# Experts picked more than once get gather tiles of their own for u as well as v, and the list of experts is made before the gathers

## The chip, the cores and the metric

The kernel runs on the 8 NeuronCores of one Trainium2 chip as one program, each core on its own 32 of 256 tokens, with no traffic between cores. The metric is the time of one launch, which is that of the slowest core, in microseconds (us). One execution is also profiled; its trace has all eight cores, and the profile's page is that of the slowest.

## The reference, cut to what matters

One encoder layer in float32: 256 tokens, width 2048. The last part, whose order and gathers are changed, is a mixture of 16,384 one-row experts:

```python
def peer(x, w_q, sub_keys, u, v):                    # 8 heads, 128 x 128 experts, 16 picks a head
    q = (x @ w_q).reshape(bsz, s, PEER_HEADS, 2, PEER_DKEY // 2)
    sc = jnp.einsum('bshpk,hpnk->bshpn', q, sub_keys)
    val, idx = lax.top_k(sc, kk)                     # top 16 of 128 keys, for each half
    cand = val[..., 0, :, None] + val[..., 1, None, :]
    top_val, top_pos = lax.top_k(cand.reshape(...), kk)
    expert = ...                                     # row key * 128 + column key
    gate = jax.nn.softmax(top_val, axis=-1)
    ...
    hid = jnp.einsum('td,ted->te', xt, u[et])        # each pick reads a row of u, 2048 wide
    w = gt * jax.nn.gelu(hid, approximate=False)
    return jnp.einsum('te,ted->td', w, v[et])        # and a row of v
```

A core has 32 tokens x 8 heads x 16 picks = 4096 picks. A row of u or v is 8 KB.

## The kernel before, in words

Everything a core multiplies comes from HBM as tiles of 128 rows x 8 KB (1 MB): about 180 weight tiles in one stream (`STREAM`), issued by SyncE (line 409), then the picked rows of u and v, gathered by GpSimd with indirect DMAs. Before the stream, small tables are loaded, among them two `decay_up` tiles of 17 partitions each.

Weight tiles go through a ring of nine slots (`weight_ring`); SyncE issues the tile at position p when TensorE (PE) has used the one at p - 9. PE takes them in stream order, and `after[AT[m, k]]` names small work that PE does behind tile k of matrix m. At the end of the stream stand `wq` (16 tiles, the queries of the experts), `pg` (16 tiles, the gate of the side input) and `ple` (2 tiles).

**Choice of the experts.** Behind `pg` tile 0, `pq_turned` transposes the queries; behind tile 1, `key_scores` multiplies them with the keys. VectorE (DVE) then takes the top sixteen (`best16`: five instructions for each of four lists, and again for two lists of sums; each waits for the one before it and is followed by a nop), and writes `expert_index` (line 1358, semaphore `experts_ready`). 128 partitions x 32 columns hold the picks: partition 32c + t is head group c and token t, column r a pick.

**The u phase.** GpSimd gathers 32 tiles of u (line 446), one for each column of `expert_index`, all 128 rows of each. Eight buffers (`U_RING`) take turns: gather n waits until DVE has used tile n - 8. DVE multiplies each tile with the tokens and sums (`hidden_of`, line 1486).

**The list for v.** Between these, PE and DVE find each distinct expert once: `code_picks` writes 0/1 tables of row and column key of each pick (lines 1386, 1387), `count_experts` (PE) makes a 128 x 128 table of counts, `hold_experts`, `rank_experts` and `split_ranks` number the experts that are held, `look_up` and `take_ranks` bring the number back to each pick (line 1413), and `list_experts` and `take_list` write `expert_index_once`, where distinct expert number i stands in tile i % 32. On PE this work stands behind `pg` tiles 12 to 15 and `ple` tile 1. Unused places hold an index past the table, and with `bounds_check` their row is not read.

**The v phase.** GpSimd gathers 32 tiles of v by that list (line 464); thirteen buffers (`V_RING`) take turns. At the end of the u phase `expert_weights` takes the gelu, and `place_weights` (PE, in the trace `decay_logs,decays` of 690 us) moves each pick's weight to its expert's place. PE then multiplies each v tile with the weights (`rows_used`). A layer norm and the store follow.

## Time and profile before

| | us |
|---|---|
| median of 3 runs | 784.15 (780.68 to 786.59) |
| the profiled execution's own time | 783.9 |
| its span on the slowest core (core 5), first to last instruction | 782.0 |
| spans of the 8 cores | 773.3 to 782.0 |

Some 1.9 us of the profiled execution lie outside the span. Instructions are timed from the start of the span; a line such as L1486 is line 1486 of the kernel. A wait of an engine is named by what ended it. The DMA share is the busy share of a core's 16 DMA engines, so that one engine at work is 0.06.

### The profile page before, as it was taken

How to read it: one execution, taken by the hardware profiler on the slowest of the kernel's cores; microseconds unless marked ns; L12 is line 12 of the kernel's file. 1: busy time of each engine (PE TensorE's matmuls, PEld its weight loads, DVE VectorE, ACT ScalarE, POOL GpSimd, SP SyncE). 2: the span in 40 equal slices, each digit the busy share in tenths (PEclk: the TensorE clock that was granted, in tenths of full speed). 3: DMA queues.
4: the chain of work that ended last, by engine and by line, in shares of the span. 5: the costliest groups of instructions: out<-in, count | busy, mean ns of one | idle time of the engine just before them, and what ended most of it. 6: DMA issues, size and time to landing. Idle time of an engine off the chain costs nothing.

```text
span 782.0 us, 7059 instructions; the slowest of 8 cores (773.3 to 782.0 us)
## 1 busy us (share of the span) xinstructions
PE 520.6 (67%) x3067; PEld 236.9 (30%) x3067; DVE 186.3 (24%) x347; ACT 66.4 (8%) x110; POOL 105.2 (13%) x103
## 2 busy tenths in 40 slices
PE   2888887887988877789665665856565170067665
PEld 2445454444765632222100101101033070061000
DVE  5217000003111001000000001002867997720001
ACT  2154000000020011010000000001020000010000
POOL 0000300000000000000000000000052476945400
PEclk9858898979999799988755555666576555558556
DMA  8999999999999999999999999999999999999992
GB/s 254 333 337 336 333 334 336 337 337 337 338 333 331 334 339 339 334 334 337 331 337 339 337 335 339 334 336 337 339 319 334 330 324 334 336 337 336 327 336 86
DMA packets 36498, 255.20 MB, mean 326 GB/s; under 512 B 4657, under 2 KB 4913, under 8 KB 5811
## 3 DMA queue, kind: packets, MB, share of 16 engines
q1 hardware_dynamic: 26996, 189.89, 72.4%
q0 software_dynamic: 9472, 64.86, 24.8%
q8 instruction: 24, 0.39, 0.2%
q14 instruction: 6, 0.05, 0.0%
HBM read 258.14 MB, written 0.26 MB: 330 GB/s over the span
## 4 chain that ended last, share of the span: by engine, by line
DMA 63%; PE 22%; DVE 9%; issue 2%; ACT 2%; POOL 1%; DVEq 0%; SPq 0%; POOLq 0%; ACTq 0%
DMA weight_ring<-w_in 28%; PE psum L473 21%; DMA weight_ring<-peer_u,expert_index 8%; DMA x_normed<-peer_v,expert_index_once 7%; DMA weight_ring<-w_out 7%; DMA weight_ring<-peer_wq 3%; DMA weight_ring<-w_proj_a 3%; DMA weight_ring<-w_ple_gate 3%; DMA weight_ring<-w_proj_b 3%; DVE weight_ring L1486 2%; POOL weight_ring L446 1%; DMA x_normed<-x_in 1%; DVE h_features L1413 1%; DVE decays L1443 1%; PE psum L489 1%
## 5 line engine op out<-in xcount | busy, mean ns | idle before, releaser
L473 PE MATMUL psum<-h_features,weight_ring 128*128 128x160 f32 (+2 forms) x576 | 121.8, 390 | 22.7 <-DMA weight_ring<-w_in 22.7
L473 PEld LDWEIGHTS psum<-h_features,weight_ring 128*128 128x128 f32 (+1 forms) x576 | 102.9, 211 | 49.7 <-DMA weight_ring<-w_in 30.0
L473 PE MATMUL psum<-weight_ring,transposed_a 128*32 128x512 f32 x384 | 77.6, 901 | 46.6 <-DMA weight_ring<-w_ple_gate 20.5
L473 PE MATMUL psum<-weight_ring,h_features 128*32 128x512 f32 (+1 forms) x640 | 71.2, 562 | 20.3 <-DMA weight_ring<-w_in 20.2
L473 PE MATMUL psum<-decay_logs,decays 128*128 128x32 f32 (+2 forms) x160 | 31.1, 390 | 66.0 <-DVE decay_logs L1478 48.5
L1486 DVE SCALAR_TENSOR_TENSOR weight_ring<-weight_ring,x_normed 128x2048 f32<-128x2048 f32 x24 | 54.7, 2289 | 13.0 <-DMA weight_ring<-peer_u,expert_index 12.8
L473 PEld LDWEIGHTS psum<-decay_logs,decays 128*128 128x128 f32 (+1 forms) x160 | 30.7, 295 | 69.4 <-issue 50.3
L473 PE MATMUL psum<-weight_ring,decay_logs 128*32 128x256 f32 (+1 forms) x192 | 46.1, 507 | 8.1 <-DMA weight_ring<-w_in 8.1
L446 POOL DMA_INDIRECT x_normed<-peer_u,expert_index x4 | 6.1, 1537 | 321.9 <-DVE expert_index L1358 321.1
L473 PE MATMUL psum<-weight_ring,expert_weight_sel 128*32 128x512 f32 x168 | 33.4, 902 | 17.6 <-DMA weight_ring<-peer_v,expert_index_once 13.3
L446 POOL DMA_INDIRECT weight_ring<-peer_u,expert_index x24 | 38.0, 1583 | 35.9 <-DVE weight_ring L1486 31.0
L473 PE MATMUL psum<-weight_ring,transposed_b 128*32 128x512 f32 x128 | 29.6, 1026 | 17.7 <-DMA weight_ring<-w_out 16.9
L473 PEld LDWEIGHTS psum<-weight_ring,transposed_a 128*32 128x32 f32 x384 | 9.6, 130 | 99.8 <-DMA weight_ring<-w_ple_gate 33.6
L473 PEld LDWEIGHTS psum<-weight_ring,h_features 128*32 128x32 f32 x640 | 17.8, 119 | 59.0 <-DMA weight_ring<-w_in 37.5
L464 POOL DMA_INDIRECT weight_ring<-peer_v,expert_index_once x21 | 27.4, 1305 | 25.9 <-PE psum L473 21.3
L473 PEld LDWEIGHTS psum<-weight_ring,decay_logs 128*32 128x32 f32 (+1 forms) x192 | 15.1, 146 | 41.8 <-issue 30.5
L1168 DVE TENSOR_SCALAR keys_by_feature<-psum,vector_table 128x256 f32<-128x256 f32 (+1 forms) x8 | 2.9, 427 | 81.2 <-PE psum L473 81.2
L473 PE MATMUL psum<-weight_ring,na_out_t 128*32 128x512 f32 x64 | 15.5, 1060 | 10.1 <-DMA weight_ring<-w_proj_a 10.1
L433 POOL DMA_DIRECT2D x_normed<-keys x1 | 0.5, 538 | 156.4 <-PE psum L473 156.4
L473 PE MATMUL psum<-weight_ring,decays 128*32 128x512 f32 x128 | 16.3, 598 | 5.2 <-DMA weight_ring<-w_in 5.2
L473 PEld LDWEIGHTS psum<-weight_ring,expert_weight_sel 128*32 128x32 f32 x168 | 4.6, 133 | 43.9 <-DMA weight_ring<-peer_v,expert_index_once 33.1
L1501 DVE SCALAR_TENSOR_TENSOR folded_sum<-residual,psum 128x512 f32<-128x512 f32 x1 | 0.7, 687 | 70.2 <-PE psum L473 70.2
(245 smaller groups left out, 383.5 us busy)
## 6 DMA issues: line engine op xcount, KB each, us to landing
weight_ring<-w_in SPq DMA_DIRECT2D x104, 1024.0 KB, 24.3
weight_ring<-w_proj_b SPq DMA_DIRECT2D x16, 1024.0 KB, 25.4
weight_ring<-w_out SPq DMA_DIRECT2D x16, 1024.0 KB, 25.8
weight_ring<-peer_wq SPq DMA_DIRECT2D x16, 1024.0 KB, 25.5
weight_ring<-w_ple_gate SPq DMA_DIRECT2D x16, 1024.0 KB, 26.0
weight_ring<-w_proj_a SPq DMA_DIRECT2D x8, 1024.0 KB, 26.3
x_normed<-x_in SPq DMA_DIRECT2D x4, 512.0 KB, 7.4
weight_ring<-w_ple SPq DMA_DIRECT2D x2, 1024.0 KB
```

The lines of the kernel that those rows point to most:

```text
L433: pool.dma_start(key_t, keys).then_inc(keys_landed, 16)
L446: pool.indirect_dma_start(out=rows_slot(n), out_offset=None, in_=peer_u, in_offset=bass.IndirectOffsetOnAxis(ap=experts[:, g:g + 1], axis= ...
L464: pool.indirect_dma_start(out=rows_slot(n), out_offset=None, in_=peer_v, in_offset=bass.IndirectOffsetOnAxis(ap=experts_v[:, g:g + 1], axi ...
L473: return pe.matmul(dst, lhs, rhs, start=start, stop=stop, skip_group_check=True)
L489: ins = pe.transpose(bank(c // 2, c % 2 * T + tt * P, c % 2 * T + (tt + 1) * P), xn[:, a:a + P], ident)
L1168: ins = dve.tensor_scalar(dst[:, fb * step:fb * step + tokens], bank(fb // 2, o, o + tokens), column(at + fb), None, ALU.add)
L1413: ins = dve.scalar_tensor_tensor(out=looked[:, at % 16 * P:(at % 16 + 1) * P], in0=bank(1 + n % 3, t * P, (t + 1) * P), scalar=1.0, in1=co ...
L1443: ins = dve.tensor_tensor(by_token(place_of, P)[:, t], along(iota_all, P)[:, t], spread_by(line_p, P)[:, t], ALU.is_equal)
L1486: dve.scalar_tensor_tensor(out=rows_slot(g), in0=rows_slot(g), scalar=1.0, in1=rows, op0=ALU.mult, op1=ALU.mult, accum_out=hidden[:, g:g + ...
L1501: ins = dve.scalar_tensor_tensor(out=cur[:], in0=rest[:], scalar=1.0, in1=bank(LIGHT_BANK["y"]), op0=ALU.mult, op1=ALU.add, accum_out=smal ...
```

## The change

1. `expert_index_once` is now used for **both** tables. An expert picked once stays in its pick's own column (its column group turned by the column's number, with the matrix `K_TURN`), and the places of picks that share an expert are marked as not to be read. The experts picked more than once stand in four more tiles (`SHARED`), so u and v have 36 gathers each. Tile 0 (`WHOLE`) is gathered whole from `expert_index`, and its picks are left out of the count.
2. For the shared tiles of u, PE transposes the rows and multiplies them with all 32 tokens (`turn_shared`, `score_shared`, `sum_shared`), with ScalarE (ACT) copying between; DVE's `hidden_of` handles the other 32. `place_weights` is gone: the weights of own tiles are spread by one DVE instruction, those of shared tiles by another.
3. `pq_turned` and `key_scores` stand behind the last `wq` tile; the five steps of `best16` are taken across the lists in turn; tables that don't depend on the picks are written earlier; the 0/1 tables are compared in bf16 and lie with the token innermost.
4. The chain from `turn_picks` to the new `turn_once` stands on PE behind `pg` tile 7, in one piece, and on DVE ahead of all of `hidden_of`. u gather 1 and all later ones wait for `once_ready`.

```diff
+SHARED = 4
+WHOLE = 1
+CHAIN_AFTER = 7
+ALL_TILES = SLOTS + SHARED
+U_ROWS = _rows_order(16, 3)      # 36 tiles of u: a shared one at places 16, 19, 22, 25
+V_ROWS = _rows_order(20, 2)
...
             pool.wait_ge(experts_ready, 1)
-            for n in range(2 * SLOTS):
-                g = n % SLOTS
-                if n < SLOTS:
-                    if n == 1:
-                        pool.wait_ge(picks_coded, 1)
-                    elif 2 <= n < U_RING:
-                        pool.wait_ge(tile_used, GATHERS + n - 2 - RING + 1)
-                    elif n >= U_RING:
-                        pool.wait_ge(hidden_done, n - U_RING + 1)
+            def index_of(r):
+                return experts[:, r:r + 1] if r < WHOLE else experts_once[:, r:r + 1]
+            for n, r in enumerate(U_ROWS):
+                if n == 1:
+                    pool.wait_ge(rows_coded, 1)
+                if n == WHOLE:
                     pool.wait_ge(once_ready, 1)
+                if r == SLOTS:
+                    pool.wait_ge(shared_ready, 1)
+                if 2 <= n < U_RING:
+                    pool.wait_ge(tile_used, GATHERS + n - 2 - RING + 1)
+                elif n >= U_RING:
+                    wait_u_done(n - U_RING)     # hidden_done, or shared_turned for a shared tile
+                pool.indirect_dma_start(
+                    out=rows_slot(n), out_offset=None, in_=peer_u,
+                    in_offset=bass.IndirectOffsetOnAxis(ap=index_of(r), axis=0),
+                    bounds_check=NKEYS * NKEYS - 1, oob_is_err=False,
+                ).then_inc(gathered[rows_place(n)], 16)
...
-            after[AT["pg", 0]].append(pq_turned)
-            after[AT["pg", 1]].append(key_scores)
-            after[AT["pg", 12]].append(count_experts)
-            after[AT["pg", 13]].append(turn_picks)
-            after[AT["pg", 14]].append(rank_experts)
-            after[AT["pg", 15]].append(look_up)
-            after[AT["ple", 1]] += [last_gains, list_experts]
+            after[AT["wq", KC - 1]] += [pq_turned, key_scores]
+            after[AT["pg", CHAIN_AFTER]] += [turn_picks, count_experts, rank_experts, look_up, turn_once]
+            after[AT["ple", 1]] += [list_shared, hidden_of_shared, last_gains]
...
-                dve.tensor_tensor(by_token(row_of, P), along(iota_all, P), spread_by(row_p, P), ALU.is_equal)
-                dve.tensor_tensor(by_token(col_of, P), along(iota_all, P), spread_by(col_p, P),
-                                  ALU.is_equal).then_inc(picks_coded, 1)
+                for n, coded, done in ((0, row_of, rows_coded), (1, col_of, picks_coded)):
+                    x = pick_b[:, n * OWN:(n + 1) * OWN].unsqueeze(1).to_broadcast([P, P, OWN])
+                    dve.tensor_tensor(coded.rearrange("p (v t) -> p v t", t=OWN), values_b.rearrange("p (v t) -> p v t", t=OWN),
+                                      x, ALU.is_equal).then_inc(done, 1)
...
-                line.step(dve.tensor_scalar(held, bank(0, 0, P), 1.0, None, ALU.min))
+                line.step(dve.tensor_scalar(held, bank(0, 0, P), 1.5, None, ALU.is_ge))
...
             code_picks()
+            hold_experts()
+            split_ranks()
+            for n in range(OWN // 4):
+                take_ranks(n)
+            list_once()
```

GpSimd's queue at the start of the gathers, with what each waits for. Before:

```order
L433 DMA x_normed<-keys 128x2048 [waits short_done]
L446 DMA x_normed<-peer_u,expert_index 128x2048 [waits experts_ready]
L446 DMA h_features<-peer_u,expert_index 128x2048 [waits picks_coded]
L446 DMA weight_ring<-peer_u,expert_index 128x2048 [waits tile_used] x6
L446 DMA x_normed<-peer_u,expert_index 128x2048 [waits hidden_done]
```

After:

```order
L461 DMA x_normed<-keys 128x2048 [waits short_done]
L486 DMA x_normed<-peer_u,expert_index 128x2048 [waits experts_ready]
L486 DMA h_features<-peer_u,expert_index_once 128x2048 [waits experts_once_ready,pick_rows_coded]
L486 DMA weight_ring<-peer_u,expert_index_once 128x2048 [waits tile_used] x6
L486 DMA x_normed<-peer_u,expert_index_once 128x2048 [waits hidden_done]
```

Every gather behind the first now stands behind the list of experts (`experts_once_ready`), which before only v waited for.

PE from the fourth last `pg` tile before, where counting, turning and ranking stand one behind each tile (`decay_logs,decays` is `count_experts`, `rank_tables,decays` is `turn_picks`):

```order
L473 MATMUL psum<-weight_ring,transposed_a 32x512 x3
L473 MATMUL psum<-decay_logs,decays 128x128 [waits picks_coded]
L473 MATMUL psum<-decay_logs,decays 128x128 x31
L473 MATMUL psum<-weight_ring,transposed_a 32x512 [waits tile_landed_5]
L473 MATMUL psum<-weight_ring,transposed_a 32x512 x3
L473 MATMUL psum<-rank_tables,decays 128x128 x12
```

PE behind `pg` tile 7 after, the end of the piece (`rank_tables,keys_by_feature` is `look_up`, `picks_by_token,constants` is `turn_once`):

```order
L513 MATMUL psum<-rank_tables 128x128
L513 MATMUL psum<-rank_tables,keys_by_feature 128x128 [waits picks_taken,ranks_split]
L513 MATMUL psum<-rank_tables,keys_by_feature 128x128 x23
...
L513 MATMUL psum<-picks_by_token,constants 128x64 [waits once_coded]
L513 MATMUL psum<-weight_ring,transposed_a 32x512 [waits tile_landed_0]
L513 MATMUL psum<-weight_ring,transposed_a 32x512 x3
```

The whole chain has moved ahead of the last eight `pg` tiles, and these now wait for `once_coded`.

## Rows read from the trace of the kernel before

**Rows 1.** The page: span, DMA share and GB/s in 40 slices, queues.

```profile
span 782.0 us, 7059 instructions; the slowest of 8 cores (773.3 to 782.0 us)
DMA  8999999999999999999999999999999999999992
...
DMA packets 36498, 255.20 MB, mean 326 GB/s; under 512 B 4657, under 2 KB 4913, under 8 KB 5811
...
q0 software_dynamic: 9472, 64.86, 24.8%
```

**Rows 2.** Stretches of core 5: us, busy us (instructions) by engine, PEclk, DMA share, GB/s.

```profile
300.00:400.00 100.00, 76.75 (x484) 22.10 (x482) 3.02 (x6) 4.06 (x7) 0.00 (x0) 0.81 1.00 335
...
580.00:590.00 10.00, 5.91 (x49) 2.55 (x50) 3.23 (x7) 5.70 (x11) 5.99 (x5) 0.89 0.99 312
...
620.00:640.00 20.00, 11.99 (x56) 11.99 (x57) 19.87 (x17) 0.21 (x1) 15.20 (x7) 0.50 0.97 319
```

**Rows 3.** The same view of the last DMA work of core 5.

```profile
764.00:766.00 2.00, 0.98 (x12) 0.04 (x6) 0.00 (x0) 0.00 (x0) 0.00 (x0) 0.50 0.84 324
766.00:768.00 2.00, 1.90 (x8) 0.17 (x8) 0.00 (x0) 0.00 (x0) 0.00 (x0) 0.50 0.18 74
768.00:770.00 2.00, 1.82 (x8) 0.20 (x8) 0.00 (x0) 0.00 (x0) 0.00 (x0) 0.50 0.07 29
...
772.00:774.00 2.00, 1.25 (x12) 0.16 (x8) 0.00 (x0) 0.00 (x0) 0.00 (x0) 0.97 0.06 25
```

**Rows 4.** The chain that ended last, at its end: start us, us, what.

```profile
690.41 13.85 PE psum L473 x64
...
742.99 31.34 DMA x_normed<-peer_v,expert_index_once
...
774.37 1.11 PE psum L473 x8
```

**Rows 5.** The same view of core 3, its last DMA work.

```profile
770.00:772.00 2.00, 1.07 (x8) 0.16 (x8) 0.00 (x0) 0.00 (x0) 0.00 (x0) 1.00 0.07 29
```

**Rows 6.** DMA issues: tile, engine, count, KB each, median us to landing.

```profile
weight_ring<-w_ple_gate SPq DMA_DIRECT2D x16, 1024.0 KB, 26.0
...
weight_ring<-decay_up SPq DMA_DIRECT2D x2, 68.0 KB
```

**Rows 7.** Spans and granted clock of three cores.

```profile
core 2: 773.3 us, clock 0.725
core 3: 780.4 us, clock 0.709
...
core 5: 782.0 us, clock 0.727
```

**Rows 8.** Timeline of core 5, choice of experts: start us, us, engine, line, operation, count.

```profile
535.81 1.12 PE L603 MATMUL psum<-constants,folded_tmp 128*128 128x128 f32 x4
...
541.11 0.29 DVE L1318 MAX8 h_features<-h_features 128x8 f32<-128x128 f32 x1 [54.11 <-ACT h_features L932]
...
549.96 0.75 DVE L1335 TENSOR_TENSOR h_features<-h_features 128x256 f32<-128x256 f32 x2
...
554.59 1.93 PE L473 MATMUL psum<-weight_ring,transposed_a 128*32 128x512 f32 x8 [0.60 <-DMA weight_ring<-w_ple_gate]
...
562.73 0.19 DVE L1358 SCALAR_TENSOR_TENSOR expert_index<-h_features 128x32 uint32<-128x32 f32 x1
...
568.59 4.42 DVE L1387 TENSOR_TENSOR decay_logs<-constants,picks_by_token 128x4096 bf16<-128x4096 f32 x1
...
574.55 3.38 PE L473 MATMUL psum<-decay_logs,decays 128*128 128x128 bf16 x32
```

**Rows 9.** Groups by line: count | busy us, mean ns | idle before.

```profile
L1486 DVE SCALAR_TENSOR_TENSOR weight_ring<-weight_ring,x_normed 128x2048 f32<-128x2048 f32 x24 | 54.7, 2289 | 13.0 <-DMA weight_ring<-peer_u,expert_index 12.8
...
L1413 DVE SCALAR_TENSOR_TENSOR h_features<-psum,decay_logs 128x128 f32<-128x128 f32 x32 | 7.1, 286 | 0.0
...
L1065 ACT ACTIVATE keys_by_feature<-psum 128x512 bf16<-128x512 f32 x8 | 4.1, 608 | 22.5 <-PE psum L473 22.5
...
L603 PE MATMUL psum<-constants,folded_tmp 128*128 128x128 f32 x8 | 2.2, 434 | 3.5 <-DVE folded_tmp L1265 3.5
...
L446 POOL DMA_INDIRECT weight_ring<-peer_u,expert_index x24 | 38.0, 1583 | 35.9 <-DVE weight_ring L1486 31.0
```

More of the change, by code:

```diff
@@ L110, with _rows_order @@
 V_RING = U_RING + (RING - ROWS_RING) + 2
+SHARED = 4
+WHOLE = 1
+CHAIN_AFTER = 7
+ALL_TILES = SLOTS + SHARED
+def _rows_order(first, every):
+    order = list(range(SLOTS))
+    for k in range(SHARED):
+        order.insert(first + every * k, SLOTS + k)
+    return order
+U_ROWS = _rows_order(16, 3)
+V_ROWS = _rows_order(20, 2)
 LIGHT = SPREAD + LATE + ("y",)
@@ new lines, in score_shared @@
+            def score_shared(j):
+                k, q = j // 4, j % 4
+                pe.wait_ge(shared_taken, j + 1)
+                if q == 0 and k >= 2:
+                    pe.wait_ge(shared_summed, k - 1)
+                for c in range(FOLD):
+                    a = (j % 4 * FOLD + c) * P
+                    ins = mm(bank(6 + k % 2, 0, P, OWN * c, OWN * (c + 1)), blocks_of(t_a)(c)(4 * q + c),
+                             shared_t[:, a:a + P], q == 0, q == 3)
+                ins.then_inc(shared_scored, 1)
@@ new lines, in sum_shared, with hidden_of_shared @@
+            def sum_shared(k):
+                pe.wait_ge(shared_summed, k + 1)
+                mm(bank(4, k * OWN, (k + 1) * OWN), tmp[:, k * P:(k + 1) * P], token, True,
+                   True).then_inc(shared_hidden, 1)
+            def hidden_of_shared():
+                wait_light_taken(pe, "pg")
+                wait_short_taken(pe, f"rows{FOLD - 1}")
+                wait_short_taken(pe, "pq_t")
+                wait_short_taken(pe, "key_scores")
+                pe.wait_ge(lookup_taken, OWN // 4)
+                for j in range(4 * SHARED + 2):
+                    if j < 4 * SHARED:
+                        turn_shared(j)
+                    if j >= 2:
+                        score_shared(j - 2)
+                    if j >= 6 and (j - 2) % 4 == 1:
+                        sum_shared((j - 2) // 4 - 1)
+                sum_shared(SHARED - 1)
@@ L1324, in _ @@
+            dve.tensor_copy(values_b.rearrange("p (v t) -> p v t", t=OWN), iota_all.unsqueeze(2).to_broadcast([P, P, OWN]))
+            dve.tensor_copy(ident_b, ident)
+            dve.tensor_scalar(above, iota_all, const[:, K_PART:K_PART + 1], None, ALU.is_gt)
+            dve.tensor_reduce(small[:, 27:28], token[:, 0:WHOLE], AX.X, ALU.add)
             wait_short_taken(dve, "key_scores")
             dve.nop(nofuse=True)
-            for q in range(4):
-                a, b = q * NKEYS, (q + 1) * NKEYS
-                k = slice(q * TOPK, (q + 1) * TOPK)
-                best16(scores[:, a:b], score_rest[:, a:b], top_v[:, k], top_i[:, k])
+            keys_of = [slice(q * NKEYS, (q + 1) * NKEYS) for q in range(4)]
@@ L1330, in _ @@
+            top_of = [slice(q * TOPK, (q + 1) * TOPK) for q in range(4)]
+            best16([(scores[:, a], score_rest[:, a], top_v[:, k], top_i[:, k]) for a, k in zip(keys_of, top_of)])
             dve.tensor_copy(top_f, top_i[:])
@@ L1336, in _ @@
             top.step(ins)
-            for hh in range(2):
-                s, k = slice(hh * square, (hh + 1) * square), slice(hh * TOPK, (hh + 1) * TOPK)
-                best16(pairs[:, s], pair_rest[:, s], pair_v[:, k], pair_p[:, k])
+            pairs_of = [slice(hh * square, (hh + 1) * square) for hh in range(2)]
+            best16([(pairs[:, a], pair_rest[:, a], pair_v[:, k], pair_p[:, k]) for a, k in zip(pairs_of, top_of)])
             for hh in range(2):
@@ L1399, in split_ranks @@
                 dve.wait_ge(ranked, 1)
[L1400 removed]
+                line.step(dve.scalar_tensor_tensor(out=rank_f[:], in0=bank(0, 2 * P, 3 * P), scalar=1.0, in1=held, op0=ALU.add,
+                                                   op1=ALU.mult))
+                line.step(dve.scalar_tensor_tensor(out=rank_u[:, 0:P], in0=rank_f[:], scalar=SHARED * P + 0.5, in1=rank_f[:],
+                                                   op0=ALU.is_lt, op1=ALU.mult))
                 dve.tensor_scalar(rank_u[:, P:2 * P], rank_u[:, 0:P], SLOTS - 1, None, ALU.bitwise_and)
```

252 lines of the change are left out of this document (158 added, 94 removed).

## The prediction

> **What bounds the kernel now.** I read the 40 slices of the page first. The DMA share is 9 in every slice but the first and last [rows 1], at 335 GB/s in the middle [rows 2], while no compute engine is full. So bytes set the time, and two questions remain: how many are saved, and whether the DMA engines are kept fed in the new order.
>
> The end of the kernel shows a third. All sixteen DMA engines work until about 766 us; then the share is 0.07 and 0.06 until 774 us, which is one engine of sixteen, at 25 to 29 GB/s [rows 3]. The last v tile waits for it (the chain ends in a DMA to 774.4 us, then PE, then the norm) [rows 4]. Core 3 shows the same at 770 to 772 us [rows 5]. One engine is thus some 8 us behind the others. At 25 GB/s a row of 8 KB takes it 0.31 us, so it is 8 / 0.31 = 25 rows behind. While all sixteen share 335 GB/s, a row takes an engine 8192 x 16 / 335,000 = 0.39 us. A likely source is the loads of `decay_up`, 2 x 68 KB = 17 rows' worth on few partitions early on [rows 6]; if they all went to one engine, it never caught up, since none was idle since.
>
> **What is saved.** Queue 0 moved 64.86 MB [rows 1]. Keys, bias and `p_own` are 1.05 + 0.33 + 0.03 of them and u is 4096 x 8192 B = 33.55 MB, so v is 29.90 MB, 3649 rows: core 5 has 447 picks that repeat an expert. The picks can also be drawn from the reference's inputs; they give the same 3649, and for the changed kernel 3160 experts picked once outside tile 0, 393 shared, and 128 rows of tile 0: 3681 rows for each table. u loses 415 rows and v gains 32 (tile 0 repeats some). Net 383 rows = 3.14 MB; at 335 GB/s that is **9.4 us**. For core 3, 3672 rows give 9.6 us; cores 0, 2 and 7 save more and are below already (core 2 at 773.3 us [rows 7]). Wider constants add 64 KB, 0.2 us. A place that is skipped isn't quite free: packets under 512 B are counted [rows 1], and with eight more gathers and some 1,400 more skips I add 0.3 us, between 0 and 1.
>
> **What the late engine makes of it.** The 128 places of a tile fall on sixteen engines, eight each. Before, u was read whole, and in v the empty places were spread by the list, so each engine had 256 + 228 rows. Now an empty place is wherever a repeated pick stood. An engine has 36 x 8 = 288 places in a table, 20% of them empty; by chance alone that scatters by the root of 288 x 0.2 x 0.8, about 7 rows, and since u and v use one list, by 14 rows together, 4.2 us at 0.31 us. The late engine saves 24 rows on average, but 24 give or take 14. The time is that of the slowest core: two cores are close (782.0 and 780.4 [rows 7]), and on any core another engine with two scatters too many (28 rows, 8.7 us) becomes as late as this one. For the worst of these I take 3.3 us off the gain, between 0 and 9. The late engine's rows also go a little faster when others have run dry (0.31 against 0.39 us), perhaps 0.4 us.
>
> The Trainium skill says in DMA: Bandwidth & Descriptors, section The descriptor swizzle, which partitions each engine writes in a transfer of 128: partitions 0 to 3 and 32 to 35 for engine 0; and its section on why a DMA increments by 16 says that 17 partitions all go to one engine, the lowest. By these pages engine 0 is the late one, and the picks give it 235 rows a table on core 5 and 240 on core 3 against a mean of 230. Letting sixteen engines of these loads share the rate, as an estimate, ends core 5 7.6 us and core 3 4.2 us sooner, the rest below both: 778.1 us for the launch. No view here names an engine, so the trace can't show that part.
>
> **Choice of experts ends sooner, but all gathers but one wait for more.** PE turned the queries at 535.8 us and DVE began at 541.1 us [rows 8], 5.3 us. Turning now starts behind `wq`'s last tile, about 3 us earlier. Of `best16` the steps keep their work and lose gaps only: 8.85 us for four lists [rows 8] may lose 1.5 us, the sums 1. `expert_index` then comes at 562.7 - 5.5 = 557.2 us. Coding starts 1.3 us later. The two comparisons cost 4.4 us each [rows 8]; in bf16 they may cost 2.2 to 4.4 each, I take 2.2 from the element count if two go at once; the trace has no bf16 comparison. With them coding ends at 563 (to 567). The Trainium skill gives tensor_tensor twice the rate in bf16 (VectorE: DVE Perf Modes, the perf-mode tier table). Against that, SBUF — State Buffer (Door 1: The DMA port swizzle) has a penalty for each access to a new 16-byte line, and the new tables are read by PE and by DVE with steps of 64 B. With it, each read of them could be some times longer. No row here shows either.
>
> From there: turning is paced by eight ACT copies of 0.6 us [rows 9] and starts with the rows' table, so it ends near 566; counting 3.4 us [rows 8], 569; held, turned, ranked and split 5 us; look-up 32 x 0.22 us (7.1 us, 32 times [rows 9]) plus waits on three banks, 8.5 us; list and turn 2 us. `once_ready` comes near **584 us**, between 581 and 597 (comparisons at the old rate +4.4, reads of the spread tables up to twice as long +8).
>
> What feeds the DMA until then: at PE's use of `pg` tile 7, 556.5 us [rows 8], eight `pg` tiles and one of `ple` are in flight; at 3.13 us each they last to about 584, and the whole tile 0 to 587. The late engine lasts some 8 us longer, to about 594. So if `once_ready` is before about 585, nothing is lost; until 592 the other fifteen idle, but the late engine doesn't, and the end stays where it was. The cover is worth 8 us; once it is gone, each us costs a us. `pg` 8 to 15 now stand behind the chain on PE: eight tiles of up to 1.93 us [rows 8]. They free the slots of gathers 2 to 7 every 2 us, where the DMA wants one every 2.5 us, so that holds nothing back. SyncE's `ple` tile 1 waits for `pg` 8 and lands late; only `residual` needs it.
>
> **The u and v phases.** DVE has 32 tiles x 2.29 us [rows 9] = 73 us, and the chain's work no longer between them; the DMA needs 3681 x 8192 B / 335 GB/s = 90 us. In 620 to 640 us DVE was full and the DMA at 319 GB/s [rows 2]: that loss of 1 us may go, for engines that aren't the late one. PE's shared tile: 16 transposes of 0.28 to 0.43 us, 16 short matmuls and 4 copies, 6 to 9 us, three tiles of gathers apart (7.5 us), behind eight buffers: hidden, at 2 to 3 us if PE falls behind. GpSimd issues 72 for 64 at 1.6 us [rows 9], one per 2.5 us: hidden. `place_weights`, 13.9 us of PE [rows 4], goes, but thirteen v buffers covered it: no gain. The end behind the last tile (774 to 782) stays.
>
> **Sum.** 783.9 - 9.4 + 0.2 + 0.3 + 3.3 - 0.4 = 777.9; with a little of the idle time of the fifteen turned to the late engine's profit, 777.5. The profiled execution (783.9) lies 0.25 below the median (784.15), so no shift.
>
> **Rivals.** (a) The late engine sets the end, its saving is partly eaten by uneven places: 775 to 781, **777.5 us**, 0.55. (b) Bytes alone count. For: the DMA is full everywhere, and if the fifteen idle while the list is made, the late one catches up its 25 rows; then the full 9.4 us and some of the 8 us tail come in: 770 to 775, say 773.5, 0.25. Against: one engine alone works for 8 us in every slow core. (c) The saving on the slowest core is nearly nothing, because an engine with 242 rows (2 x 242 = 484, what it had before) is or becomes the late one: 781 to 785, 783, 0.13. (d) Slower: the list comes too late. Place: GpSimd, which stands at gather 1. If `once_ready` is past 592, all sixteen idle; past 598 the 6 us gained are spent, and at 605 the launch takes 791. It needs spread-table reads three or four times as slow, or PE clocked down throughout: 0.07.
>
> A change under 1% (7.8 us) can't be told from none here. Below 776.3 lie (b) and a quarter of (a): 0.40. Over 792: part of (d), 0.04. The range 770.5 to 785.5 leaves out the ends of (b) and (d).
>
> **What would show it.** u and v both move 30 MB in the changed kernel, queue 0 some 61.7 MB: right for the saving. At the end of the slowest core, a share of 0.06 for 8 us or more and thirds of a us a row: (a) or (c); no such tail: (b). The windows of 575 to 595 us: a share under 0.9 means that the list was late; near 0, (d). `experts_once_ready`'s gather should be issued near 584 us, the two bf16 comparisons at 2.2 us. I am wrong if a wait inside the u phase, on PE's shared tiles, stops GpSimd's queue.

## The result, and the profile after

The changed kernel takes **792.38 us** (789.61 to 794.21, 4 runs), the kernel before in the same group 783.58 us (780.68 to 786.59, 4 runs): a ratio of 1.0098, 95% interval 1.0062 to 1.0134. It is slower by 1%; 777.5 us was forecast, 770.5 to 785.5 as the range. The profiled execution took 792.51 us.

Of the page after, the lines that answer to [rows 1]:

```profile
span 790.6 us, 7498 instructions; the slowest of 8 cores (776.0 to 790.6 us)
DMA  9999999999999999999999999999929999999991
GB/s 267 327 335 331 337 331 334 333 330 334 339 335 339 326 343 333 325 335 338 334 339 344 337 331 340 334 337 335 329 91 302 336 337 330 325 339 335 324 329 79
DMA packets 37651, 252.15 MB, mean 319 GB/s; under 512 B 6192, under 2 KB 6320, under 8 KB 7346
...
q0 software_dynamic: 10624, 61.73, 23.5%
```

Queue 0 moved 61.73 MB, the 61.7 that were forecast: the saving of bytes is there. But one slice, the thirtieth, has a DMA share of 2 and 91 GB/s where the kernel before had 9. That is the stretch before the list of experts. In stretches of core 5 (columns as in [rows 2]):

```profile
560.00:570.00 10.00, 9.91 (x64) 6.33 (x57) 2.65 (x2) 4.03 (x8) 0.00 (x0) 0.84 0.99 331
570.00:575.00 5.00, 2.90 (x13) 1.40 (x11) 1.46 (x6) 1.41 (x2) 0.00 (x0) 0.50 0.77 283
575.00:580.00 5.00, 4.19 (x40) 3.85 (x40) 3.84 (x25) 0.15 (x1) 0.00 (x0) 0.55 0.24 103
580.00:585.00 5.00, 1.86 (x24) 1.35 (x24) 5.00 (x37) 0.00 (x0) 0.00 (x0) 1.00 0.08 34
585.00:590.00 5.00, 3.34 (x18) 1.22 (x22) 4.11 (x15) 0.00 (x0) 1.32 (x1) 0.66 0.04 15
590.00:595.00 5.00, 5.00 (x52) 1.38 (x48) 2.58 (x15) 0.00 (x0) 3.97 (x4) 1.00 0.85 267
```

The sum of (1 - share) x length over these is 15.2 us of DMA time. In [rows 2] the same place of the kernel before has 0.99. At the kernel's end the share falls in steps, 0.71, 0.33, 0.11, where [rows 3] fell from 0.84 to 0.18 at once:

```profile
770.00:772.00 2.00, 1.68 (x12) 0.20 (x8) 0.00 (x0) 0.00 (x0) 0.00 (x0) 0.50 0.71 246
774.00:776.00 2.00, 1.39 (x12) 0.16 (x8) 0.00 (x0) 0.00 (x0) 0.00 (x0) 0.99 0.33 139
778.00:780.00 2.00, 1.04 (x8) 0.16 (x8) 0.00 (x0) 0.00 (x0) 0.00 (x0) 1.00 0.11 45
```

The timeline of core 5 (columns as in [rows 8]) and, last, two groups of a view by line, of 540 to 600 us (as [rows 9]):

```profile
557.65 1.06 POOL L486 DMA_INDIRECT x_normed<-peer_u,expert_index  x1 [314.83 <-DVE expert_index L1470]
558.16 2.29 DVE L1503 TENSOR_TENSOR decays<-decay_logs,picks_in_bf 128x4096 bf16<-128x4096 bf16 x1
559.22 1.94 PE L513 MATMUL psum<-weight_ring,transposed_a 128*32 128x512 f32 x8 [0.56 <-DMA weight_ring<-w_ple_gate]
...
561.21 28.39 SPq L437 DMA_DIRECT2D weight_ring<-w_ple  x2
...
587.64 0.18 DVE L1546 CAST expert_index_once<-picks_by_token 128x32 uint32<-128x32 f32 x1
588.67 2.32 POOL L486 DMA_INDIRECT h_features<-peer_u,expert_index_once  x1 [29.97 <-DVE expert_index_once L1546]
```

```profile
L1532 DVE SCALAR_TENSOR_TENSOR h_features<-psum,decay_logs 128x128 f32<-128x128 f32 x32 | 9.2, 362 | 1.1 <-PE psum L513 1.1
L513 PE MATMUL psum<-decay_logs,decays 128*128 128x128 bf16 x32 | 7.5, 409 | 0.0
```

GpSimd stood 30.0 us at gather 1. `expert_index` came at 556.6 us (forecast 557.2) and a bf16 comparison took 2.29 us (forecast 2.2). But counting took 7.5 us instead of 3.4, and the 32 products of the look-up 9.2 us instead of 7.1 [rows 9]; so the list came at 587.6 us, forecast 584 with a range to 597. SyncE issued `ple` tile 1 28 us after tile 0.

What ended too early is the cover. At PE's use of `pg` tile 7 (559.2 us) I counted eight `pg` tiles, one of `ple` and a whole tile as still to move: 10 tiles, 10.5 MB, 31 us. The windows, with 0.8 us at the first one's rate ahead of them, show that after 559.2 us only 3.6 + 1.4 + 0.5 + 0.2 = 5.7 MB moved before the list was there. The other 4.8 MB, 14 us at 335 GB/s, had thus been moved before: PE can use a tile only when the last of its parts has landed, and by then the other engines are further on. How far apart the sixteen are shows in windows of 1 us of the same core:

```profile
573.00:574.00 1.00, 0.39 (x3) 0.20 (x3) 0.19 (x1) 0.41 (x2) 0.00 (x0) 0.50 0.59 246
577.00:578.00 1.00, 1.00 (x12) 1.00 (x10) 1.00 (x7) 0.00 (x0) 0.00 (x0) 0.50 0.25 107
581.00:582.00 1.00, 0.48 (x9) 0.43 (x8) 1.00 (x7) 0.00 (x0) 0.00 (x0) 1.00 0.06 25
586.00:587.00 1.00, 0.34 (x2) 0.34 (x2) 0.54 (x5) 0.00 (x0) 0.00 (x0) 0.65 0.06 25
589.00:590.00 1.00, 1.00 (x12) 0.31 (x8) 1.00 (x1) 0.00 (x0) 1.00 (x1) 0.64 0.00 0
```

They run dry one after another between 573 and 581 us, and one works until 587 us.

The chain that ended last runs (as [rows 4]) through the wait and, later, through PE's 64 matmuls of the list of shared experts, in the place of the 64 of `place_weights`, which are gone:

```profile
583.43 2.65 DVE h_features L1532 x19
588.67 10.62 DMA h_features<-peer_u,expert_index_once
...
608.29 13.84 PE psum L513 x64
```

### The profile page after: what moved, and what is told of

Its sections match the earlier page's. It is cut to its first block, busy times and chain, and to the rows that moved or that the text cites. A ratio compares the mean times of both kernels' runs of the same rounds, so it can differ in the third digit from the quotient of the medians.

```text
span 790.6 us, 7498 instructions; the slowest of 8 cores (776.0 to 790.6 us)
## 1 busy us (share of the span) xinstructions
PE 534.4 (68%) x3237; PEld 236.9 (30%) x3237; DVE 183.2 (23%) x362; ACT 75.8 (10%) x129; POOL 113.5 (14%) x111
## 2 busy tenths in 40 slices
DMA packets 37651, 252.15 MB, mean 319 GB/s; under 512 B 6192, under 2 KB 6320, under 8 KB 7346
## 3 DMA queue, kind: packets, MB, share of 16 engines
q0 software_dynamic: 10624, 61.73, 23.5%
## 4 chain that ended last, share of the span: by engine, by line
DMA 67%; PE 22%; DVE 3%; issue 3%; POOL 2%; ACT 2%; POOLq 0%; SPq 0%; ACTq 0%; DVEq 0%
DMA weight_ring<-w_in 28%; PE psum L513 21%; DMA weight_ring<-peer_v,expert_index_once 10%; DMA weight_ring<-w_out 7%; DMA weight_ring<-peer_wq 7%; DMA weight_ring<-w_ple_gate 3%; DMA weight_ring<-w_proj_a 3%; DMA h_features<-peer_u,expert_index_once 3%; DMA weight_ring<-w_proj_b 3%; DMA x_normed<-peer_u,expert_index_once 2%; DVE h_features L1532 1%; POOL weight_ring L504 1%; PE psum L840 1%; DMA x_normed<-x_in 1%; DVE decays L1576 1%
## 5 line engine op out<-in xcount | busy, mean ns | idle before, releaser
L513 PE MATMUL psum<-h_features,weight_ring 128*128 128x160 f32 (+2 forms) x576 | 118.5, 383 | 23.5 <-DMA weight_ring<-w_in 23.5
L513 PEld LDWEIGHTS psum<-h_features,weight_ring 128*128 128x128 f32 (+1 forms) x576 | 100.3, 206 | 49.8 <-DMA weight_ring<-w_in 30.7
L513 PE MATMUL psum<-weight_ring,transposed_a 128*32 128x512 f32 x384 | 73.5, 873 | 33.5 <-DMA weight_ring<-w_proj_b 12.2
L513 PE MATMUL psum<-weight_ring,h_features 128*32 128x512 f32 (+1 forms) x640 | 69.3, 543 | 26.0 <-DMA weight_ring<-w_in 26.0
L513 PE MATMUL psum<-weight_ring,expert_weight_sel 128*32 128x512 f32 x192 | 38.6, 890 | 47.2 <-DVE expert_weight_sel L1624 24.0
L513 PE MATMUL psum<-weight_ring,decay_logs 128*32 128x256 f32 (+1 forms) x192 | 47.7, 531 | 6.6 <-DMA weight_ring<-w_in 6.6
L486 POOL DMA_INDIRECT x_normed<-peer_u,expert_index x1 | 1.1, 1057 | 314.8 <-DVE expert_index L1470 314.8
L486 POOL DMA_INDIRECT weight_ring<-peer_u,expert_index_once x26 | 42.7, 1641 | 15.8 <-DVE weight_ring L1630 9.9
L513 PEld LDWEIGHTS psum<-weight_ring,transposed_a 128*32 128x32 f32 x384 | 10.7, 133 | 86.0 <-DMA weight_ring<-peer_wq 30.0
L513 PE MATMUL psum<-decay_logs,decays 128*128 128x12 f32 (+1 forms) x96 | 21.4, 381 | 11.0 <-DVE decays L1576 11.0
L513 PEld LDWEIGHTS psum<-decay_logs,decays 128*128 128x128 f32 (+1 forms) x96 | 18.4, 271 | 14.4 <-DVE decays L1576 11.9
```

What stands on the lines that cost most here:

```text
L486: pool.indirect_dma_start(out=rows_slot(n), out_offset=None, in_=peer_u, in_offset=bass.IndirectOffsetOnAxis(ap=index_of(r), axis=0), boun ...
L513: return pe.matmul(dst, lhs, rhs, start=start, stop=stop, skip_group_check=True)
```

## The experiments

Sixteen kernels in four groups, those of one group on one chip with the kernel before. DMA share is that of 540 to 640 us, the mean of the eight cores' rows in the profiled execution; the kernel before has 0.99. x3, x6 and x14 gather by a list from which a fixed table takes the places to skip, so their output is not the reference's.

| run | group | us | before | ratio (95%) | share |
|---|---|---|---|---|---|
| changed kernel | first | 792.38 | 783.58 | 1.0098 (1.0062 to 1.0134) | 0.88 |
| x1 before, even loads | A | 781.62 | 784.26 | 0.9962 (0.9942 to 0.9981) | 0.99 |
| x2 after, even loads | A | 785.74 | 784.26 | 1.0016 (0.9999 to 1.0033) | 0.91 |
| x3 list not awaited | A | 783.94 | 784.26 | 1.0020 (0.9996 to 1.0043) | 0.91 |
| x4 two whole tiles | A | 787.25 | 784.26 | 1.0038 (1.0013 to 1.0062) | 0.89 |
| x5 changed kernel again | B | 779.46 | 773.89 | 1.0068 (1.0047 to 1.0090) | 0.90 |
| x6 list early, piece late | B | 789.24 | 773.89 | 1.0197 (1.0163 to 1.0231) | 0.76 |
| x7 columns token-major | B | 771.41 | 773.89 | 0.9973 (0.9953 to 0.9992) | 0.96 |
| x8 piece in five parts | B | 776.73 | 773.89 | 1.0025 (1.0008 to 1.0042) | 0.93 |
| x9 x7 and even loads | C | 767.98 | 772.78 | 0.9924 (0.9898 to 0.9951) | 0.97 |
| x10 x9, two whole tiles | C | 766.94 | 772.78 | 0.9922 (0.9895 to 0.9949) | 0.98 |
| x11 x8, shared tiles later | C | 775.53 | 772.78 | 1.0029 (1.0008 to 1.0049) | 0.92 |
| x12 x10, look-up later | C | 768.91 | 772.78 | 0.9947 (0.9927 to 0.9967) | 0.97 |
| x13 as x9 | D | 768.94 | 773.31 | 0.9931 (0.9907 to 0.9956) | 0.97 |
| x14 x13, even places | D | 767.32 | 773.31 | 0.9912 (0.9893 to 0.9932) | 0.96 |
| x15 x11, list taken later | D | 770.82 | 773.31 | 0.9959 (0.9944 to 0.9974) | 0.98 |
| x16 x12, list taken later | D | 767.63 | 773.31 | 0.9917 (0.9899 to 0.9934) | 0.98 |

Groups B to D ran some 10 us faster in every version, the kernel before included; only ratios are compared between groups. From 300 to 540 us core 0 of the kernel before moved 337 GB/s in the first group and core 0 of x5 340.

### The late engine: x1 and x2

```diff
-                return slot(AT[m, k], 0, GLA_K, 32 * k, 32 * k + RANK + 1), decay_up[k]
+                return slot(AT[m, k], 0, GLA_K, 32 * k, 32 * (k + 1)), decay_up[k]
-    up = np.zeros((2, RANK + 1, GLA_K), w.dtype)
+    up = np.zeros((2, 32, GLA_K), w.dtype)
```

> The kernel before with one edit: the two decay_up tiles are loaded as 32 partitions each (rows of zeros added in the input, never multiplied) instead of 17. If the lone late DMA engine is late because those two loads all went to it, they now spread over sixteen and the 8 us at a share of 0.06 at the end go: 776 to 779 us against 783.6, with the share falling from 0.9 to 0 within some 3 us. If the engine is slow by itself, or late from elsewhere, the time stays at 782 to 785 and the lone share stays.

> The changed kernel with the same edit. Theory of the dry stretch: between 574 and 590 us the fifteen engines idle and the late one catches up there, so its lateness costs nothing any more and spreading it gains little: 790 to 793 us. Rival, that uneven rows and the late engine add up at the end: 784 to 786 us.

In the kernel before the edit gives 0.4% (3 us), not the 5 to 8 us that `decay_up` as the whole cause would give. A tail remains: core 3 of x1 has a share of 0.17, 0.14 and 0.07 in the three windows from 766 to 772 us, and core 3 before had 0.07 in the last of them too [rows 5]. So these two loads are one part of the lag, and the rest has another source, which no run found. The changed kernel with the edit gave the rival's number (785.7); against its ratio in the other groups, 1.0068 and 1.0098, it is 4 to 6 us. x9 against x7 gives the same in ratio: 0.9924 against 0.9973.

### The dry stretch: x3, x4, x5, x6

x3 takes the list from `expert_index` at once, masked by constants, and keeps all the work of the chain:

```diff
+            dve.tensor_tensor(experts_once[:, 0:SLOTS], once_f[:], const[:, K_SKIP:K_SKIP + SLOTS], ALU.add).then_inc(once_ready, 1)
...
-                dve.tensor_copy(experts_once[:, 0:SLOTS], row_p).then_inc(once_ready, 1)
+                dve.tensor_copy(listed_once[:], row_p)
```

> The changed kernel, but the own tiles of u and v are gathered by a list that is ready with expert_index: all picks, less 806 places skipped by a fixed table, 50 or 51 for each sixteenth of the partitions (the list of the real single picks is made as before and not used, so the output is not the reference's). Same chain on PE and DVE, same bytes within 0.1 MB, but gather 1 doesn't wait for the list. If waiting for the list is what costs: no stretch with a DMA share under 0.8, and 9.4 us under the kernel before, 773 to 777 us. If the loss is in the u phase (shared tiles on PE, skips) it stays at 786 to 792.

The DMA ran dry all the same. First two windows of core 5, then, from the view of waits of 550 to 620 us (us in total, times, longest), what GpSimd stood at:

```profile
560.00:580.00 20.00, 16.10 (x111) 11.61 (x110) 8.88 (x56) 3.79 (x7) 0.00 (x0) 0.64 0.85 291
580.00:600.00 20.00, 11.61 (x83) 3.30 (x83) 17.02 (x46) 0.60 (x1) 10.47 (x6) 0.78 0.56 195
```

```profile
POOL weight_ring L489 <- PE psum L516: 28.2, 1, 28.2
```

Gather 2 lands in a slot of the weight ring, and PE frees it with `pg` tile 9, which stands behind the whole piece. GpSimd waits 28.2 us for it with the list in hand (27.2 to 28.5 us on the eight cores). So the change built two waits of nearly one length: for the list, and for the ring. Taking one away leaves the other. The bytes were not quite the same: x3 read 1.2 MB more as the mean of its cores (62.22 for 61.03 MB in queue 0), some 3.5 us.

x4 gathers two tiles whole (`WHOLE = 2`), x5 is the changed kernel itself, and x6 is x3 with the piece behind `pg` tile 12 (`CHAIN_AFTER = 12`).

> The changed kernel with WHOLE = 2: gather 1 is whole too and waits for expert_index and the coded rows alone. It gives the DMA 3.1 us more of work ahead of the dry stretch and costs some 26 rows more in each table (1.3 us). Theory of the dry stretch: 2 us faster than the changed kernel, 789 to 791 us. If the dry stretch costs nothing: 1 us slower, 793 to 794.

> The changed kernel itself, beside the other versions of this group on one chip. Both theories expect 790 to 794 and a ratio near 1.010. It is the control for the even decay_up loads in the changed kernel (785.7) and for the two kernels below.

> The list is masked from expert_index at once, 806 of 4096 places of each table skipped as in the version before (so the result is not the reference's), and PE's piece from turning to the turned list stands behind pg tile 12, whose output nobody gathers by. Theory (the dry stretch of 570 to 595 us cost the gain, half of it by the late list and half by the ring slots that stay taken while PE works through the piece): no stretch of 560 to 600 us under a share of 0.9, some 775 us, at least 8 us under the same list with the piece behind pg tile 7 (783.9). Rival (skips and unevenness of the list cost it, the stretch is only where the late engine catches up): 782 to 785.

x6 missed, and shows the same wait again, further on (of core 5, 550 to 620 us):

```profile
POOL weight_ring L489 <- PE psum L516: 45.2, 5, 27.0
```

With the piece behind `pg` tile 12, gathers 2 to 5 get their slots, but that of gather 6 comes free with `pg` 13, behind the piece: GpSimd issued gather 5 at 574.6 and gather 6 at 602.7 us, and on each of the eight cores the longest wait is 27.0 or 27.1 us. The dry stretch only moved to 580 to 620 us and grew, to a share of 0.76 over the hundred us, and the launch with it, to 1.0197. A third wait lies close behind. The eight buffers of u come free by `hidden_of`, which on DVE stands behind the chain; DVE was done with tile 0, whose buffer gather 8 takes, only at 602.7 us too. What that wait would cost by itself, no run shows.

x4's 787.3 has no control in its group. By ratio it is 1.0038 against 1.0068 and 1.0098 of the changed kernel, 2 to 5 us less, the way that the theory of the dry stretch has it.

### The price of one us: x7

```diff
-                    ins = mm(bank(0, 0, P), of_token(row_of, t), of_token(col_of, t), t == 0, t == OWN - 1)
+                    ins = mm(bank(0, 0, P), of_token(row_of, t), by_token(col_of, t), t == 0, t == OWN - 1)
-                for n, coded, done in ((0, row_of, rows_coded), (1, col_of, picks_coded)):
+                for n, coded, done in ((0, row_of, rows_coded),):
+                dve.tensor_tensor(by_token(col_of, P), along(iota_all, P), spread_by(col_p, P),
+                                  ALU.is_equal).then_inc(picks_coded, 1)
-                                                   in1=col_of.rearrange("p (v t) -> p t v", t=OWN)[:, at], op0=ALU.mult, op1=ALU.mult,
+                                                   in1=col_of[:, at * P:(at + 1) * P], op0=ALU.mult, op1=ALU.mult,
```

> The changed kernel with the columns' 0/1 table written with the pick innermost, as before the change, so that the comparison takes 4.4 us again instead of 2.3, counting reads one of its two operands without steps, and the look-up's 32 products read it without steps. Theory (strided reads make the chain 5 to 7 us longer): counting 3.4 to 4 us instead of 7.5, look-up 0.215 us a product instead of 0.285, the list 3 to 5 us earlier, and as every us of the dry stretch costs one, 787 to 789 us. Rival (the launch does not hang on the list's time, since the late engine is the one that sets it): unchanged, 791 to 793.

Core 5 of x5 and then of x7, the timeline:

```profile
545.17 0.19 DVE L1470 SCALAR_TENSOR_TENSOR expert_index<-h_features 128x32 uint32<-128x32 f32 x1
...
552.83 7.52 PE L513 MATMUL psum<-decay_logs,decays 128*128 128x128 bf16 x32
...
575.79 0.18 DVE L1546 CAST expert_index_once<-picks_by_token 128x32 uint32<-128x32 f32 x1
```

```profile
546.01 0.19 DVE L1470 SCALAR_TENSOR_TENSOR expert_index<-h_features 128x32 uint32<-128x32 f32 x1
...
554.29 2.28 PE L513 MATMUL psum<-decay_logs,decays 128*128 128x128 bf16 x32 [0.39 <-DVE decay_logs L1505]
...
569.07 0.18 DVE L1548 CAST expert_index_once<-picks_by_token 128x32 uint32<-128x32 f32 x1
```

From `expert_index` to the list it is 30.6 us in x5 and 23.1 in x7: 7.6 us less, although the columns' comparison costs 4.4 us again. The launch is 8.05 us shorter. That is about one us of launch for each us of the list's time in this one pair, and the effect is larger than the theory's 3 to 5 us. The mean share accounts for 5.5 of the 8 us (0.956 for 0.901 over the hundred us); where the rest comes from is open. The strided 0/1 table had saved 2.1 us where it was written and cost more where it was read. The rival (the late engine alone sets the launch) is out.

Core 5 over 540 to 640 us, x5 and then x7:

```profile
540.00:640.00 100.00, 59.95 (x385) 37.50 (x381) 73.81 (x160) 10.76 (x20) 45.93 (x27) 0.61 0.89 301
```

```profile
540.00:640.00 100.00, 61.44 (x432) 38.97 (x432) 79.60 (x171) 13.65 (x26) 49.29 (x30) 0.61 0.95 318
```

### Mending it: x8 to x12, x15, x16

x8 cuts the piece so that ring slots come free between its parts, and has x7's columns and x1's loads:

```diff
-WHOLE = 1
+WHOLE = 4
-            after[AT["pg", CHAIN_AFTER]] += [turn_picks, count_experts, rank_experts, look_up, turn_once]
+            after[AT["pg", 7]] += [turn_picks, count_experts]
+            after[AT["pg", 8]] += [rank_experts]
+            after[AT["pg", 9]] += [lambda: look_up(0, 4)]
+            after[AT["pg", 10]] += [lambda: look_up(4, 6)]
+            after[AT["pg", 11]] += [lambda: look_up(6, 8), turn_once]
```

> The changed kernel with three edits meant to mend it: PE's piece cut in five parts behind pg tiles 7 to 11, so that ring slots come free between them; four tiles gathered whole instead of one, so that the gathers have work before the list is there; the columns' table as in the run above, and decay_up loaded on 32 partitions. About 7 u and v tiles' worth of repeated picks are read again in the whole tiles, 40 to 60 rows, some 1.3 us. Theory: share over 0.9 in 560 to 600 us, 777 to 780 us. Rival (unevenness and skips): 783 to 786, no better than the even decay_up loads in the changed kernel alone.

The ratio, 1.0025, is the rival's. Its core 5 has no dry stretch up to 600 us (1.00, 0.98, 0.99, 1.00, 1.00, 0.98 in windows of 10 us), but 0.82 and 0.68 in the two that follow. Waits of core 5, 560 to 630 us:

```profile
POOL x_normed L486 <- DVE expert_index_once L1600: 10.1, 1, 10.1
...
DVE picks_by_token L1593 <- PE psum L513: 8.7, 1, 8.7
```

The first shared gather waits for the list of shared experts. DVE takes that list behind its tile 8 from 64 matmuls that PE makes behind `ple` tile 1, and with the gathers now ahead of it in the DMA this tile lands late.

> The changed kernel with the columns' table token-major (ratio 0.9973 alone) and decay_up loaded on 32 partitions (0.9962 in the kernel before). Theory (one DMA engine is held up by the loads of 17 partitions and carries its lag to the end, whatever the list's time): the two add, ratio 0.991 to 0.995. Rival (the dry stretch before the list lets the late engine catch up, so the even load is worth nothing here): 0.997.

> The same with two tiles gathered whole: the DMA has one more tile of work, 3.1 us, before it runs dry, and reads some 13 rows of each table again (0.6 us). Theory (every us of the dry stretch costs one, and some 4 to 5 us of it are left): 2 to 3 us less than with one whole tile. Rival (what is left of the stretch is the late engine's to catch up in): equal within 1 us, or slower by 0.6.

x9 is x7 with the even loads; within the intervals they add (0.9973 x 0.9962 is 0.9935, measured 0.9924 and in x13 0.9931). A second whole tile (x10) changes nothing that can be told, 0.9922 for 0.9924, with a share from 0.97 to 0.98: what its rival expected, as in x9 there was little of the stretch left.

x11 puts the shared tiles of u later (`U_ROWS = _rows_order(22, 3)`); x12 is x10 with the shared tiles at 19 and

```diff
-            after[AT["pg", CHAIN_AFTER]] += [turn_picks, count_experts, rank_experts, look_up, turn_once]
+            after[AT["pg", 7]] += [turn_picks, count_experts, rank_experts]
+            after[AT["pg", 8]] += [look_up, turn_once]
```

> The version with PE's piece in five parts and four whole tiles, with the shared tiles of u at places 22, 25, 28, 31 instead of 16, 19, 22, 25. Its windows of 600 to 620 us had shares of 0.82 and 0.68 while GpSimd stood 10.1 us at the first shared gather for the list of shared experts, which PE makes behind ple tile 1. Theory (that wait cost 5 us): share over 0.95 from 540 us to the end of the gathers, ratio 0.994 to 0.998 against 1.0025 before. Rival (the parts delay something else): no gain.

> Columns token-major, decay_up on 32 partitions, two whole tiles, and the look-up behind pg tile 8 instead of 7, in PE's 1.5 us of waiting for the split ranks, which also lets SyncE issue ple tile 1 during the look-up; the shared tiles at places 19, 22, 25, 28. Theory (the dry stretch is what is in flight set against the list's time): 8 KB x 128 more in flight is 3.1 us of cover for 0.5 us of delay, so no share under 0.9 from 540 us on, ratio 0.985 to 0.989. Rival (byte count and uneven engines bound it): the same as with the look-up behind tile 7.

Both missed. The reason in x11 is one that I had read wrongly in x8. Waits of x11, core 0, 560 to 620 us:

```profile
POOL h_features L486 <- DVE h_features L1636: 10.3, 1, 10.3
...
DVE picks_by_token L1593 <- PE psum L513: 9.3, 1, 9.3
```

The shared gathers had only been the first to show it. DVE itself stands 9.3 us in the middle of `hidden_of` (8.4 to 11.0 us on the eight cores), and any gather that wants a buffer waits with it. In x12 the same wait is 0.7 to 5.0 us, so it explains less of that loss. x15 is x11 and x16 is x12 (with the shared tiles at 22) with one more edit:

```diff
-                      8: [take_list], 18: [residual]}
+                      14: [take_list], 18: [residual]}
```

> PE's piece in five parts, four whole tiles, shared tiles at places 22, 25, 28, 31 (ratio 1.0029), with one more edit: DVE takes the list of shared experts behind its tile 14 instead of behind tile 8. There it stood 8.7 us for PE's 64 matmuls behind ple tile 1, with GpSimd 10.3 to 13.3 us behind it. Theory (that wait is the whole of the loss in 600 to 620 us): share over 0.95 there and 4 to 6 us less, ratio 0.995 to 0.998. Rival (the wait is hidden by what is in flight): as before, 1.003.

> Columns token-major, decay_up on 32 partitions, two whole tiles, look-up behind pg tile 8 (ratio 0.9947), now with the shared tiles at places 22, 25, 28, 31 and the shared list taken behind tile 14. Its 600 to 620 us had a share of 0.82. Theory (as in the run above): 3 to 4 us less, ratio 0.988 to 0.991, the fastest. Rival: 0.995, and the control stays the fastest.

Core 2 of x11, then of x15:

```profile
600.00:620.00 20.00, 11.96 (x57) 11.86 (x56) 8.85 (x15) 0.00 (x0) 6.12 (x4) 0.50 0.67 230
```

```profile
600.00:620.00 20.00, 8.58 (x41) 8.48 (x40) 19.45 (x23) 0.00 (x0) 17.25 (x10) 0.50 0.99 337
```

The wait is gone on every core, the mean share of 540 to 640 us goes from 0.92 to 0.98, and the ratio from 1.0029 to 0.9959: 5.4 us for 5.7 us of DMA time. x16 gained 0.3% on x12, with intervals that just overlap, reached neither its theory's 0.991 nor the first place, and stands with x9, x10 and x13: all four are faster than both kernels, by 0.7 to 0.8% than the one before, and their intervals overlap. x15 stays behind them; its four whole tiles read repeated picks again (queue 0 of core 5 moved 62.76 MB, in x13 61.73).

### Uneven places: x13 and x14

x14 awaits the list as x13 does, adds two small DVE instructions ahead of it, and swaps only what is skipped: the masked `expert_index` stands in the list's place.

> The changed kernel with the columns' table token-major and decay_up on 32 partitions, again, as the control for the next. Both theories: ratio 0.990 to 0.995.

> As the control, the list awaited at the same time and every instruction kept, but the gathers by the list read expert_index with 781 places a table set to skip (the same number on each DMA engine's partitions, by the order of the partitions) in place of the places of the shared picks, so the result is not the reference's. On core 5 that is 27 rows a table more than the real list, 1.3 us. Prediction's theory (uneven empty places cost the slowest core 3.3 us): 2 us less than the control. Rival (the lag in the last 10 us has another source, such as an engine's own pace): 0 to 1.5 us more than the control.

The end of the DMA work on the slowest core of each, first x13 (core 1), then x14 (core 2):

```profile
742.00:744.00 2.00, 1.94 (x8) 0.20 (x8) 0.00 (x0) 0.00 (x0) 0.00 (x0) 0.50 0.94 328
746.00:748.00 2.00, 2.00 (x16) 0.29 (x8) 0.00 (x0) 0.00 (x0) 0.00 (x0) 0.50 0.76 311
750.00:752.00 2.00, 1.05 (x8) 0.16 (x8) 0.00 (x0) 0.00 (x0) 0.00 (x0) 1.00 0.33 139
754.00:756.00 2.00, 0.90 (x8) 0.20 (x8) 0.00 (x0) 0.00 (x0) 0.00 (x0) 0.75 0.14 57
```

```profile
746.00:748.00 2.00, 1.72 (x12) 0.20 (x8) 0.00 (x0) 0.00 (x0) 0.00 (x0) 0.50 0.95 340
750.00:752.00 2.00, 0.65 (x8) 0.17 (x8) 0.00 (x0) 0.00 (x0) 0.00 (x0) 0.94 0.97 332
754.00:756.00 2.00, 1.49 (x8) 0.20 (x8) 0.00 (x0) 0.00 (x0) 0.00 (x0) 0.50 0.26 107
756.00:758.00 2.00, 2.00 (x12) 0.20 (x8) 0.00 (x0) 0.00 (x0) 0.00 (x0) 0.50 0.06 25
```

With uneven places the engines finish one after another over some 14 us; with even ones nearly all work until 754 us and the last is 4 us behind. All cores show it: the DMA time lost in the last 30 us of DMA work, summed as (1 - share) over windows of 1 us, is 6.7 us as the mean of the cores of x13 and 3.0 us in x14.

The launch is 1.6 us shorter, with overlapping intervals, but x14 moved more: queue 0 has 62.22 MB as the mean of its cores, x13 61.03, so 1.2 MB or 3.5 us at 340 GB/s. Together that makes about 5 us, a sum of a measured and a worked-out part. A second reading needs less working out. The mask skips 806 places as in x3, not 781, so on core 5 the two kernels move the same (61.76 and 61.73 MB in queue 0), and on core 3 nearly (61.75 and 61.58). As the mean of six runs core 5 takes 763.9 us in x13 and 759.4 in x14, core 3 763.7 and 761.2. Against even places the uneven ones thus cost 3 to 5 us. The kernel before was not even either: it lost 5.1 us in its last 30 us by the same sum, the changed kernel 7.8 and x5 7.2. Against the kernel before they cost 2 to 3 us more by that measure.

## Why the prediction was wrong

**The saving of bytes was right**: 3.1 MB less in queue 0, as forecast. So were `expert_index` (556.6 for 557.2 us) and the bf16 comparison (2.29 for 2.2 us).

**The step that failed is the cover**: "eight `pg` tiles and one of `ple` are in flight; at 3.13 us each they last to about 584, and the whole tile 0 to 587. The late engine lasts some 8 us longer, to about 594." I took all engines' remaining work from the moment at which PE used tile 7, which is the late engine's clock, and then gave the late engine 8 us more. Those 8 us should have been taken off the others, and they were too few: 4.8 MB, 14 us, had gone ahead. The profile has 0.59 in 573 to 574 us and 0.24 in 575 to 580 us, and the last engine was done at 587 us, not 594. That the sixteen lie 14 us apart at this place and 8 us at the kernel's end, I had no row for; why they do, no run shows.

**The rest of that step failed too**: "until 592 the other fifteen idle, but the late engine doesn't, and the end stays where it was." In x5 the time in which no engine worked is 0.4 to 2.6 us on the eight cores (windows of 1 us), in x7 0 to 0.1 us, so the last engine gained 1 us or so, and the launch 8. In x3 some engine was at work in every window on six cores, and the launch still was 7 to 11 us over what had been expected, 3.5 us of them for its bytes. So the idle time of the others counts, long before the last one stops. No view names an engine; whether one that idles here is the last one at the end stays open.

Rival (d) therefore did not need the far slower reads that I had asked of it: the list came at 587.6, well inside my 581 to 597, and the launch was the 791 us or so of that rival.

**"Once it is gone, each us costs a us" was right** as far as one pair shows it (x7: 7.6 us for 8.05), and it is what decided the sign. **"`pg` 8 to 15 ... holds nothing back" was wrong**: x3's gather 2 waited 28.2 us for the slots behind them. I looked at how fast these tiles go once the piece is over, not at what can be issued while it lasts.

**The chain's reads were mis-sized.** Counting was put at 3.4 us and took 7.5, the look-up 7.1 and took 9.2. The bound (+8 us) held, the chosen value (0) did not. x7, which takes the steps away from these two readers, got 5.2 us (counting) and 2.4 us (look-up) back. The Trainium skill names, in SBUF — State Buffer, Door 1: The DMA port swizzle, a penalty for each access that crosses to a new 16-byte line, and the new table is read in steps of 64 B. The trace agrees for PE's moving operand and for DVE; for PE's weight loads it does not, which took 148 ns with steps and 145 without (the kernel before).

**Uneven places** were put at 3.3 us; the runs have 2 to 5 us, by what one compares with, so the size was about right. The share's fall in steps shows that several engines share in it, and not one. **The late engine** was real but not all `decay_up`: even loads gave 3 us of its 8. (A row of 8 KB at 25 GB/s takes 0.33 us, not 0.31; that changes nothing.)

Summed again with what was measured, for group B: -9.4 (bytes) + 0.5 (constants, skips) + 2 to 5 (places) + 8.9 (0.99 - 0.901 of 100 us) = +2 to +5 us; measured +5.6. For the first group, with 10.7 us of dry stretch: +4 to +7; measured +8.8. For x7, with 3.4 us of stretch: -3.5 to -0.5; measured -2.5. The two versions with the dry stretch come out 1 to 5 us slower than the sum; that rest is open.

## What to carry to other kernels

Where DMA is the bound and a chain of small work must end before the next transfers can be issued, what hides the chain is what lies in the queues, counted from the engines that are ahead; the time at which a consumer uses a tile is that of the engine behind. Moving such a chain forward on an in-order engine also takes along everything behind it that frees buffers: ask for each resource of the next transfer (index, slot, buffer) who frees it, and whether that stands behind the chain. Lay a table out for its readers, above all for those on that chain, when it is written once and read 32 times.

## What the runs showed of the hardware

- A bf16 matmul of 128x128 with a moving operand read in steps of 64 B came every 0.235 us (7.52 us for 32, x5), six a us at a granted clock of 1.00 and of 0.50 alike. With the same operand contiguous one came every 0.071 us at 0.98 to 1.00 (2.28 us for 32, x7), and every 0.106 us at mostly 0.50 (3.38 us for 32, the kernel before [rows 8]). The stationary operand kept its steps in both; its loads took 148 and 153 ns on average.
- DVE's product of PSUM with a bf16 table: 370 ns on average with steps of 64 B (x5), 286 ns without (x7); one started every 0.285 and 0.211 us.
- tensor_tensor of 128x4096 took 2.29 us with all operands bf16 and 4.42 us with f32 operands [rows 8].
- A place that is skipped still is a packet: packets under 512 B rose from 4657 [rows 1] to 6192, and queue 0 rose by 1152 packets, 1024 of them the places of eight more gathers, though fewer rows were read.
- In a long run of full tiles the sixteen DMA engines of core 5 came to lie 14 us apart (0.59 of share at 573 us, 0.06 until 587 us, in the changed kernel).
- With the skipped places spread evenly over the partitions (x14), one of sixteen still ended 4 us after the rest (0.06 of share at 25 GB/s). Why, no run shows.
